# Masked softmax of three attention kinds: add, maximum and scaling in one VectorE instruction per token tile

## Chip, cores and metric

One core of one Trainium2 chip. The metric is the device time of one execution in microseconds. The whole network below is one launch; no other core works.

## What is computed

Twelve residual sublayers on 256 tokens of width 1024, then three of a second block. Four of them hold causal attention with eight heads each: two MLA layers, one differential layer and one layer with dilated heads. Cut to what matters here:

```python
# MLA (two layers), 8 heads
sc = einsum('bqhd,bkhd->bhqk', qb, kb) * scale
p = softmax(where(mask, sc, -inf), axis=-1)
# differential attention (one layer), 8 heads with two maps each
p = softmax(where(mask, sc, -inf), axis=-1)
a = p[:, :, 0] - lam * p[:, :, 1]
# dilated heads (one layer), per pattern, merged by denominators
m = max(s, axis=-1);  p = exp(s - m[..., None]);  l = sum(p, axis=-1)
```

A fifth attention, over a memory of 256 tokens, has no mask. Between attentions stand feed-forward layers and one state-space layer. Each sublayer of the first block also needs a "modulation" row, a product of a condition vector with a weight matrix of 12 MB.

## The kernel before, in words

Activations lie with features on partitions and the 256 tokens along the free axis; weights stream from HBM in blocks of 1 MB through four buffers. Products are kept accurate by splitting weight and activation in two halves: ScalarE rounds a weight block (`whi`, L703), VectorE takes the remainder (`wlo`, L1115), and TensorE does three matmuls per tile (L1818). The feed-forward layers consist of little else.

**The heads.** Each attention runs as a pipeline over heads, written out by hand on four engines, one program per engine in program order, tied by semaphores. For head h:

- TensorE makes the scores in one bank of PSUM per map (L2052): 128 queries by 128 keys for the first token tile, 128 by 256 for the second, 384 columns in all.
- VectorE's `maxima(h)` (L1407) adds the mask and moves the scores to the buffer `prob` in SBUF (L1418, one instruction of 384 columns per map), takes the row maximum of each token tile (L1421, two per map), and multiplies all maxima of the head by minus the scale (L1423). Between these steps it waits for its own last result (`link`). Then it signals `maxed`.
- ScalarE takes exp(scale · score + bias) of each tile (L739) and, but for dilated heads, the row sums.
- VectorE's `normal(h)` (L1425) takes the reciprocal of the sums (L1433) and scales the tiles (L1437); differential heads also scale by lambda (L1435) and combine two maps (L1441); dilated heads first multiply by a table with row sums (L1430).
- TensorE transposes the result (L2063), ScalarE copies it (L703), TensorE multiplies it with the values (L2079), and `output` on VectorE takes the head out of PSUM (L1453, L1457, L1460).

VectorE goes through the heads in the order `maxima(i)`, `normal(i-1)`, `output(i-4)`; TensorE in the order scores(i), transposes(i-2), values(i-3), where scores(i) wait for `maxed` of head i-2:

```python
for i in range(heads + 4):
    if i < heads: maxima(i)
    if 1 <= i <= heads: normal(i - 1)
    if i >= 4: output(i - 4)
```

**The modulation.** GpSimd works through the modulation matrix of the next sublayer in 16 units of half a row block. A unit is a small tick (L651), three scalings (L660) and three additions (L665), each on 128x512 in SBUF; in the MLA layers VectorE does the first two row blocks itself. The sum goes to ScalarE (`mod_hi`), then VectorE (`mod_lo`, L1396), then TensorE. These wait in the output projection of the same layer, in each engine's program order: on VectorE `mod_lo` stands behind the remainder of the next layer's first weight block (L1115) and ahead of the residual sums (L1242).

**Weight loads** are issued by SyncE in order; a load waits until TensorE has used the block that lay in its buffer.

Of the kernel before, what the change touches and what calls it, by code (L numbers as in the profile page):

```python
# [26 lines left out]
ALU = mybir.AluOpType  # L27
AX = mybir.AxisListType.X
# [12 lines left out]
LN_EPS, RMS_EPS = 1e-5, 1e-6  # L41
ALPHA = (2.0 * DEPTH) ** 0.25
NEG = -1e30
HALF = 1024
SLOT = 2 * HALF
RAW = 4
CW = P + S
# [308 lines left out]
def program(nc, plan, A, out, first, second):  # L356
# [4 lines left out]
    with ctx:  # L361
# [46 lines left out]
        unit, mask = at("unit", [P, P], room(4 * P), F32R), at("mask", [P, P], room(4 * P), F32R)  # L408
# [30 lines left out]
        prob = at("prob", [P, 4, HALF], o_z)  # L439
        probT = at("probT", [P, 2, 512], o_s1 + 4 * 12 * S)  # L440
        stat = at("stat", [P, 4, 16], room(256))
# [29 lines left out]
        ps = ctx.enter_context(nc.psum_tensor("ps", [P, 8, 512], F32))  # L471

        def kc(name, lo=0, hi=None):
            o, w = first[1][name]
            return K1[:, o + lo:o + (w if hi is None else hi)]

        def kc2(name, lo=0, hi=None):
            o, w = second[1][name]
            return K2[:, o + lo:o + (w if hi is None else hi)]
# [22 lines left out]
        def score_bank(h, m=0, maps=1):  # L502
            return 4 + h % 2 if maps == 1 else 4 * (1 - h % 2) + m
# [21 lines left out]
        s = {k: sem(k) for k in SEMS}  # L525
# [167 lines left out]
        def _(act):  # L693
# [34 lines left out]
            def attend(n, heads, scale, kind):  # L728
                maps = 2 if kind == "diff" else 1
                full = kind == "xatt"  # L730
                width = 512 if full else CW
                tiles = ((0, S), (S, 2 * S)) if full else ((0, P), (P, CW))

                def exps(h):
                    act.wait_ge(s["maxed"], n["maxed"] + h + 1)
                    for m in range(maps):
                        for t, (a, b) in enumerate(tiles):
                            src = ps[:, 4 + h % 2, a:b] if full else prob[:, h % 4, m * width + a:m * width + b]
                            i = nc.scalar.activation(prob[:, h % 4, m * width + a:m * width + b], src, ACT.Exp,  # L739
                                                     bias=stat[:, h % 4, 4 + 2 * m + t:5 + 2 * m + t], scale=scale,  # L740
                                                     accum_out=None if kind == "dilated" else stat[:, h % 4, 8 + 2 * m + t:9 + 2 * m + t])
                    i.then_inc(s["exped"], 1)

                def turned(h):
                    act.wait_ge(s["turned"], n["turned"] + h + 1)
                    if h >= 2:
                        act.wait_ge(s["mixed"], n["mixed"] + h - 1)
                    copy(probT[:, h % 2, 0:width], ps[:, turned_bank(h), 0:width]).then_inc(s["turned_out"], 1)

                def rounded(h):  # L750
                    act.wait_ge(s["mixed"], n["mixed"] + h + 1)
                    if kind == "xatt":
                        copy(H_hi[:, 2 * h:2 * h + 2, :], ps[:, mixed_bank(h), :].rearrange("p (c n) -> p c n", c=2)).then_inc(s["mixed_hi"], 1)
                    else:
                        copy(H_hi[:, h, :], ps[:, mixed_bank(h), 0:S]).then_inc(s["mixed_hi"], 1)

                for i in range(heads + 4):
                    if i < heads:
                        exps(i)
                    if 2 <= i < heads + 2:  # L760
                        turned(i - 2)
                    if i >= 4 and kind in ("mla", "xatt"):
                        rounded(i - 4)
# [334 lines left out]
        def _(dve):  # L1098
            step = [0]

            def link(ins):

                step[0] += 1
                ins.then_inc(dve_step, 1)
                dve.wait_ge(dve_step, step[0])
# [293 lines left out]
            def attend(n, heads, scale, kind):  # L1399
                maps = 2 if kind == "diff" else 1  # L1400
                full = kind == "xatt"
                width = 512 if full else CW
                tiles = ((0, S), (S, 2 * S)) if full else ((0, P), (P, CW))

                dve.wait_ge(s["ax_ready"], n["ax_ready"])

                def maxima(h):  # L1407
                    b = h % 4
                    dve.wait_ge(s["scores"], n["scores"] + h + 1)
                    if h >= 4:  # L1410
                        dve.wait_ge(s["turned"], n["turned"] + h - 3)
                    if full:
                        link(nc.vector.tensor_reduce(stat[:, b, 0:2], ps[:, 4 + h % 2, :].rearrange("p (t k) -> p t k", t=2), AX, ALU.max))
                    else:
                        for m in range(maps):
                            src = ps[:, score_bank(h, m, maps), 0:CW]
                            mask = kc("causal") if kind != "dilated" else kc2("dil_add")
                            link(tt(prob[:, b, m * CW:(m + 1) * CW], src, mask, ALU.add))  # L1418
                        for m in range(maps):
                            for t, (x, y) in enumerate(tiles):  # L1420
                                i = nc.vector.tensor_reduce(stat[:, b, 2 * m + t:2 * m + t + 1], prob[:, b, m * CW + x:m * CW + y], AX, ALU.max)  # L1421
                        link(i)
                    ts(stat[:, b, 4:4 + 2 * maps], stat[:, b, 0:2 * maps], -scale, None, ALU.mult).then_inc(s["maxed"], 1)  # L1423

                def normal(h):  # L1425
                    b = h % 4
                    dve.wait_ge(s["exped"], n["exped"] + h + 1)
                    if kind == "dilated":
                        for t, (x, y) in enumerate(tiles):
                            i = stt(prob[:, b, x:y], prob[:, b, x:y], 1.0, kc2("dil_times", x, y), ALU.mult, ALU.mult,  # L1430
                                    accum_out=stat[:, b, 8 + t:9 + t])
                            link(i)
                    link(nc.vector.reciprocal(stat[:, b, 12:12 + 2 * maps], stat[:, b, 8:8 + 2 * maps]))  # L1433
                    if kind == "diff":
                        link(ts(stat[:, b, 14:16], stat[:, b, 14:16], tiny[:, 0:1], None, ALU.mult))  # L1435
                    for t, (x, y) in enumerate(tiles):
                        i = ts(prob[:, b, x:y], prob[:, b, x:y], stat[:, b, 12 + t:13 + t], None, ALU.mult)  # L1437
                    if kind == "diff":
                        link(i)
                        for t, (x, y) in enumerate(tiles):  # L1440
                            i = stt(prob[:, b, x:y], prob[:, b, CW + x:CW + y], stat[:, b, 14 + t:15 + t], prob[:, b, x:y],  # L1441
                                    ALU.mult, ALU.add)
                    i.then_inc(s["probs"], 1)

                def output(h):
                    if kind in ("mla", "xatt"):
                        dve.wait_ge(s["mixed_hi"], n["mixed_hi"] + h + 1)
                        if kind == "xatt":
                            r = slice(2 * h, 2 * h + 2)
                            tt(H_lo[:, r, :], ps[:, mixed_bank(h), :].rearrange("p (c n) -> p c n", c=2), H_hi[:, r, :].bitcast(F32), ALU.subtract)\  # L1450
                                .then_inc(s["mixed_out"], 1)
                        else:
                            tt(H_lo[:, h, :], ps[:, mixed_bank(h), 0:S], H_hi[:, h, :].bitcast(F32), ALU.subtract).then_inc(s["mixed_out"], 1)  # L1453
                        return
                    dve.wait_ge(s["mixed"], n["mixed"] + h + 1)
                    if kind == "diff":
                        nc.vector.tensor_copy(O1[:, h, :], ps[:, mixed_bank(h), 0:S]).then_inc(s["mixed_out"], 1)  # L1457
                    else:
                        r = slice(64 * (h % 2), 64 * (h % 2) + 64)
                        nc.vector.tensor_copy(O1[r, h // 2, :], ps[r, mixed_bank(h), 0:S]).then_inc(s["mixed_out"], 1)  # L1460

                for i in range(heads + 4):
                    if i < heads:
                        maxima(i)
                    if 1 <= i <= heads:
                        normal(i - 1)
                    if i >= 4:
                        output(i - 4)
# [961 lines left out]
```

## Time and profile before

| | us |
|---|---|
| three runs | 2978.69, 2987.21, 2991.61 |
| median of them | 2987.21 |
| profiled execution, its own time | 2985.24 |
| its span in the profile | 2983.5 |

The profiled execution has its own time, 1.7 us above the span from its first to its last recorded instruction. Busy shares of that span: TensorE 91%, VectorE 64%, GpSimd 49%, ScalarE 44%.

In the timeline and in the chain of waits a row begins with its start in us from the start of the span and its length. "x3" is three instructions merged in one row. The brackets of a timeline row give the idle time of the engine ahead of it and what ended it.

### The profile page before, as it was taken

To read this page: it belongs to the slowest core of one execution; us is meant where nothing else is said; L and a number is where in the kernel's file an instruction comes from. 1 tells how busy PE (TensorE), PEld (TensorE's weight loads), DVE (VectorE), ACT (ScalarE), POOL (GpSimd) and SP (SyncE) were. 2 spreads that over 40 slices of the span, in tenths; PEclk is the share of its full clock that TensorE was granted. 3 is DMA by queue.
4 is the path that set the end of the run, shared out by engine and by line. 5 is a ranking of instruction groups with operands and counts; after the bars stand their busy time and mean duration, and the time that the engine had idled before them with its cause. 6 is when DMAs were issued, how large, how long until landed. Compare 5 with 4: busy or idle time off the path is not lost.

```text
span 2983.5 us, 49727 instructions
## 1 busy us (share of the span) xinstructions
PE 2716.2 (91%) x20735; PEld 2603.8 (87%) x20735; DVE 1895.9 (64%) x2117; ACT 1302.7 (44%) x1508; POOL 1447.4 (49%) x1134
## 2 busy tenths in 40 slices
PE   3998699999995999999988999999879989789999
PEld 3998589999983899999985999999759989589998
DVE  6656866576558765766677665765776555684654
ACT  2435454454443544544555543544434434344443
POOL 0890949759486297594790198495370000000000
PEclk7999999999996899999999999999889989789999
DMA  7775557667662476676660576675535544134453
GB/s 278 257 257 171 189 170 266 224 217 267 212 220 98 157 266 225 218 266 213 227 206 5 184 263 240 205 265 214 184 131 197 188 140 147 51 113 142 148 181 122
DMA packets 357447, 576.24 MB, mean 193 GB/s; under 512 B 22271, under 2 KB 297914, under 8 KB 357178
## 3 DMA queue, kind: packets, MB, share of 16 engines
q1 hardware_dynamic: 357306, 574.29, 56.7%
q8 instruction: 97, 1.59, 0.2%
q14 instruction: 44, 0.36, 0.0%
HBM read 573.20 MB, written 1.05 MB: 192 GB/s over the span
## 4 chain that ended last, share of the span: by engine, by line
PE 74%; DVE 9%; POOL 8%; ACT 3%; issue 3%; DMA 2%; SPq 1%; POOLq 0%; DVEq 0%; ACTq 0%
PE ps L1818 61%; POOL mod_acc L665 5%; PE ps L1868 4%; POOL mod_w L660 2%; PE ps L1876 1%; DVE wlo L1115 1%; ACT whi L703 1%; PE ps L2236 1%; DMA raw<-in_ffn_w_in_dram 1%; PE ps L1979 1%; PE ps L1974 1%; PE ps L1933 1%; DMA mod_w<-in_w_mod_dram 1%; DVE z L1242 1%; SPq L615 0%
## 5 line engine op out<-in xcount | busy, mean ns | idle before, releaser
L1115 DVE TENSOR_TENSOR wlo<-raw,whi 128x2048 fp32r<-128x2048 f32 x387 | 977.4, 2528 | 587.1 <-ACT whi L703 585.6
L1818 PE MATMUL ps<-H_hi,whi 128*128 128x256 f32 x3776 | 1076.9, 285 | 36.8 <-issue 17.5
L1818 PE MATMUL ps<-H_lo,whi 128*128 128x256 f32 x3776 | 1072.0, 284 | 0.0
L1818 PE MATMUL ps<-H_hi,wlo 128*128 128x256 f32 x3776 | 1071.7, 284 | 0.0
L703 ACT ACTIVATE whi<-raw 128x2048 fp32r<-128x2048 f32 (+1 forms) x402 | 760.0, 1892 | 633.6 <-DMA raw<-in_ffn_w_out_dram 244.2
L665 POOL TENSOR_TENSOR mod_acc<-mod_acc,mod_w 128x512 f32<-128x512 f32 x450 | 799.3, 1803 | 0.0
L1818 PEld LDWEIGHTS ps<-H_hi,whi 128*128 128x128 f32 x3776 | 728.3, 193 | 44.2 <-issue 34.1
L1818 PEld LDWEIGHTS ps<-H_lo,whi 128*128 128x128 f32 x3776 | 728.3, 193 | 1.2 <-issue 1.0
L1818 PEld LDWEIGHTS ps<-H_hi,wlo 128*128 128x128 f32 x3776 | 728.3, 193 | 0.0
L1818 PE MATMUL ps<-A_hi,whi 128*128 (+1 forms) x1880 | 536.8, 286 | 18.0 <-DVE wlo L1115 17.8
L1818 PE MATMUL ps<-A_hi,wlo 128*128 (+1 forms) x1880 | 534.4, 284 | 0.0
L1818 PE MATMUL ps<-A_lo,whi 128*128 (+1 forms) x1816 | 516.4, 284 | 0.0
L651 POOL TENSOR_TENSOR pool_tick<-cond 128x1 f32<-128x1 f32 x168 | 125.7, 748 | 785.5 <-DVE ax L1167 607.7
L660 POOL TENSOR_SCALAR mod_w<-mod_w,cond 128x512 f32<-128x512 f32 x450 | 458.7, 1035 | 0.0
L1818 PEld LDWEIGHTS ps<-A_hi,whi 128*128 128x128 f32 x1880 | 363.5, 193 | 21.8 <-issue 20.3
L1818 PEld LDWEIGHTS ps<-A_hi,wlo 128*128 128x128 f32 x1880 | 363.2, 193 | 0.0
L1818 PEld LDWEIGHTS ps<-A_lo,whi 128*128 128x128 f32 x1816 | 351.1, 193 | 0.5
L677 POOL TENSOR_TENSOR cross<-cross 128x512 f32<-128x512 f32 x4 | 6.7, 1679 | 535.6 <-DVE cross L1735 535.6
L1374 DVE TENSOR_TENSOR A_lo<-am,A_hi 128x512 f32 (+1 forms) x99 | 101.1, 1021 | 213.0 <-ACT A_hi L703 212.8
L822 ACT ACTIVATE sg<-ps 128x512 f32<-128x512 f32 x99 | 59.0, 596 | 354.7 <-PE ps L1818 324.3
L1868 PE MATMUL ps<-H_hi,whi 128*128 128x256 f32 x480 | 146.2, 330 | 21.5 <-ACT H_hi L809 14.2
L1868 PE MATMUL ps<-H_hi,wlo 128*128 128x256 f32 x480 | 142.8, 324 | 0.0
(364 smaller groups left out, 2893.6 us busy)
## 6 DMA issues: line engine op xcount, KB each, us to landing
raw<-in_ffn_w_in_dram SPq DMA_DIRECT2D x176, 1024.0 KB, 5.2
mod_w<-in_w_mod_dram SPq DMA_DIRECT2D x180, 768.0 KB, 5.6
raw<-in_ffn_w_out_dram SPq DMA_DIRECT2D x88, 1024.0 KB, 4.9
raw<-in_w_gate_up_dram SPq DMA_DIRECT2D x22, 1024.0 KB, 5.1
raw<-in_ssm_w_in_dram SPq DMA_DIRECT2D x20, 1024.0 KB, 8.0
raw<-in_w_in_dram SPq DMA_DIRECT2D x14, 1024.0 KB, 5.0
raw<-in_diff_w_in_dram SPq DMA_DIRECT2D x12, 1024.0 KB, 7.2
raw<-in_w_down_dram SPq DMA_DIRECT2D x11, 1024.0 KB, 4.9
```

The lines of the kernel that those rows point to most:

```text
L651: nc.gpsimd.tensor_tensor(pool_tick[:, 2 * k + half:2 * k + half + 1], cond[:, 0:1], cond[:, 0:1], ALU.add)
L660: nc.gpsimd.tensor_scalar(w[:, r], w[:, r], cond[:, k:k + 1], 1.0, ALU.mult, ALU.mult).then_inc(pool_step, 1)
L665: added = nc.gpsimd.tensor_tensor(total[:, r], total[:, r], w[:, r], ALU.add)
L703: return nc.scalar.activation(dst, src, ACT.Copy)
L822: nc.scalar.activation(sg[:, i // 2 % 2], ps[:, bank(p):bank(p) + 2, 0:S], ACT.Silu)\
L1115: tt(wlo[b % RAW][:, r], raw[b % RAW][:, r], whi[b % RAW][:, r].bitcast(F32), ALU.subtract).then_inc(w_lo, 1)
L1242: stt(z[:, c, :], ybank(g, c), gw[:, c:c + 1], ax[:, c, :], ALU.mult, ALU.add).then_inc(s["z_ready"], 1)
L1374: tt(A_lo[:, r, :], am[:, j % 2], A_hi[:, r, :].bitcast(F32), ALU.subtract).then_inc(s["a_lo"], 1)
L1818: m = pe.matmul(out, l, r, start=first and i == 0, stop=last and i == 2, skip_group_check=rest)
L1868: pe.matmul(ps[:, bank(g.p + i) + c, 0:S], w[(g.b + i) % RAW][:, r], H_hi[:, k, :], start=k == 0 and w is whi, stop=False)
L1876: m = pe.matmul(ps[:, bank(g.p + i) + c, 0:S], whi[(g.b + i) % RAW][:, r], H_lo[:, k, :], start=False, stop=k == DC - 1)
L1933: m = pe.matmul(ps[0:6, 7, :], pick[:, 5 - j:11 - j], x[:, j // 3, r], start=j == 0 and x is not mod_lo, stop=j == 5 and x is mod_lo)
```

## The change

For MLA, differential and dilated heads, each map and each token tile gets one custom VectorE instruction in place of its share of three. `tensor_tensor_reduce` writes (score + mask) · (-scale) to `prob` and the minimum of what it wrote, started from 3e38, to the place from which ScalarE reads its bias. ScalarE then takes exp(-1.0 · prob + bias), which is the same value as before. A head with one map thus has two instructions where it had four, a differential head four where it had seven. The waits of VectorE for its own results between them are gone, and the row maxima are no longer kept. The memory attention keeps its old steps.

```diff
--- before.py
+++ after.py
@@ -41,6 +41,7 @@
 LN_EPS, RMS_EPS = 1e-5, 1e-6
 ALPHA = (2.0 * DEPTH) ** 0.25
 NEG = -1e30
+FAR = 3e38
 HALF = 1024
 SLOT = 2 * HALF
 RAW = 4
@@ -737,7 +738,7 @@
                         for t, (a, b) in enumerate(tiles):
                             src = ps[:, 4 + h % 2, a:b] if full else prob[:, h % 4, m * width + a:m * width + b]
                             i = nc.scalar.activation(prob[:, h % 4, m * width + a:m * width + b], src, ACT.Exp,
-                                                     bias=stat[:, h % 4, 4 + 2 * m + t:5 + 2 * m + t], scale=scale,
+                                                     bias=stat[:, h % 4, 4 + 2 * m + t:5 + 2 * m + t], scale=scale if full else -1.0,
                                                      accum_out=None if kind == "dilated" else stat[:, h % 4, 8 + 2 * m + t:9 + 2 * m + t])
                     i.then_inc(s["exped"], 1)
 
@@ -1411,16 +1412,14 @@
                         dve.wait_ge(s["turned"], n["turned"] + h - 3)
                     if full:
                         link(nc.vector.tensor_reduce(stat[:, b, 0:2], ps[:, 4 + h % 2, :].rearrange("p (t k) -> p t k", t=2), AX, ALU.max))
-                    else:
-                        for m in range(maps):
-                            src = ps[:, score_bank(h, m, maps), 0:CW]
-                            mask = kc("causal") if kind != "dilated" else kc2("dil_add")
-                            link(tt(prob[:, b, m * CW:(m + 1) * CW], src, mask, ALU.add))
-                        for m in range(maps):
-                            for t, (x, y) in enumerate(tiles):
-                                i = nc.vector.tensor_reduce(stat[:, b, 2 * m + t:2 * m + t + 1], prob[:, b, m * CW + x:m * CW + y], AX, ALU.max)
-                        link(i)
-                    ts(stat[:, b, 4:4 + 2 * maps], stat[:, b, 0:2 * maps], -scale, None, ALU.mult).then_inc(s["maxed"], 1)
+                        ts(stat[:, b, 4:4 + 2 * maps], stat[:, b, 0:2 * maps], -scale, None, ALU.mult).then_inc(s["maxed"], 1)
+                        return
+                    for m in range(maps):
+                        for t, (x, y) in enumerate(tiles):
+                            mask = kc("causal", x, y) if kind != "dilated" else kc2("dil_add", x, y)
+                            i = nc.vector.tensor_tensor_reduce(prob[:, b, m * CW + x:m * CW + y], ps[:, score_bank(h, m, maps), x:y], mask,
+                                                               -scale, FAR, ALU.add, ALU.min, stat[:, b, 4 + 2 * m + t:5 + 2 * m + t])
+                    i.then_inc(s["maxed"], 1)
 
                 def normal(h):
                     b = h % 4
```

## Rows read from the trace of the kernel before

**Rows 1.** the page, chain that ended last, share of the span by engine
```profile
PE 74%; DVE 9%; POOL 8%; ACT 3%; issue 3%; DMA 2%; SPq 1%; POOLq 0%; DVEq 0%; ACTq 0%
```

**Rows 2.** chain of waits, first MLA layer, its end: start us, us, what
```profile
386.45 3.78 POOL mod_acc L665 x3
...
390.32 2.78 ACT mod_hi_att L703
...
393.12 0.04 DVE mod_lo L1396
```

**Rows 3.** the same view, second MLA layer
```profile
2216.95 3.77 POOL mod_acc L665 x3
```

**Rows 4.** timeline, differential layer, VectorE: start us, us, what
```profile
909.20 0.23 DVE L1435 TENSOR_SCALAR stat<-stat,tiny 128x2 f32<-128x2 f32 x1
...
914.44 1.06 DVE L1435 TENSOR_SCALAR stat<-stat,tiny 128x2 f32<-128x2 f32 x1
...
917.97 1.14 DVE L1418 TENSOR_TENSOR prob<-ps,K 128x384 f32<-128x384 f32 x2
...
924.08 1.14 DVE L1418 TENSOR_TENSOR prob<-ps,K 128x384 f32<-128x384 f32 x2
```

**Rows 5.** timeline, differential layer, GpSimd
```profile
909.26 0.22 POOL L651 TENSOR_TENSOR pool_tick<-cond 128x1 f32<-128x1 f32 x1 [5.68 <-DMA mod_w<-in_w_mod_dram]
...
915.43 0.20 POOL L651 TENSOR_TENSOR pool_tick<-cond 128x1 f32<-128x1 f32 x1
```

**Rows 6.** timeline, differential layer, TensorE
```profile
953.41 0.90 PE L2063 MATMUL ps<-K,prob 128*128 128x128 f32 x3 [4.11 <-DVE prob L1441]
```

**Rows 7.** timeline, dilated heads, TensorE
```profile
2558.09 0.90 PE L2063 MATMUL ps<-K,prob 128*128 128x128 f32 x3 [1.12 <-DVE prob L1437]
...
2560.87 0.90 PE L2063 MATMUL ps<-K,prob 128*128 128x128 f32 x3 [0.30 <-DVE prob L1437]
...
2579.42 0.90 PE L2063 MATMUL ps<-K,prob 128*128 128x128 f32 x3 [0.65 <-DVE prob L1437]
```

**Rows 8.** windows, dilated heads: us, busy of PE PEld DVE ACT POOL, PEclk, DMA
```profile
2570.00:2575.00 5.00, 5.00 (x16) 2.77 (x15) 4.13 (x19) 2.11 (x6) 0.00 (x0) 0.50 0.01 2
```

**Rows 9.** groups by line and shape, VectorE, dilated heads: busy us, mean ns
```profile
L1418 DVE TENSOR_TENSOR prob<-ps,K 128x384 f32<-128x384 f32 x8 | 4.4, 556 | 6.0 <-PE ps L2052 6.0
L1430 DVE SCALAR_TENSOR_TENSOR prob<-prob,K 128x256 f32<-128x256 f32 x8 | 3.4, 424 | 0.3
...
L1421 DVE TENSOR_REDUCE stat<-prob 128x1 f32<-128x256 f32 x8 | 3.3, 409 | 0.0
...
L1421 DVE TENSOR_REDUCE stat<-prob 128x1 f32<-128x128 f32 x8 | 2.3, 286 | 0.3
L1430 DVE SCALAR_TENSOR_TENSOR prob<-prob,K 128x128 f32<-128x128 f32 x8 | 2.3, 285 | 0.0
L1423 DVE TENSOR_SCALAR stat<-stat 128x2 f32<-128x2 f32 x8 | 1.4, 169 | 0.3
...
L1430 DVE DVE_READ_ACCUMULATOR prob<-prob,K 128x1 f32 x16 | 1.3, 82 | 0.0
```

**Rows 10.** the same view, differential layer
```profile
L1423 DVE TENSOR_SCALAR stat<-stat 128x4 f32<-128x4 f32 x8 | 3.7, 463 | 0.3
```

**Rows 11.** the same view, first MLA layer
```profile
L1423 DVE TENSOR_SCALAR stat<-stat 128x2 f32<-128x2 f32 x8 | 4.5, 558 | 0.3
```

**Rows 12.** timeline, VectorE, both MLA layers after the heads
```profile
390.00 2.37 DVE L1115 TENSOR_TENSOR wlo<-raw,whi 128x2048 fp32r<-128x2048 f32 x1 [5.46 <-ACT whi L703]
...
2213.84 2.55 DVE L1115 TENSOR_TENSOR wlo<-raw,whi 128x2048 fp32r<-128x2048 f32 x1 [6.00 <-ACT whi L703]
```

**Rows 13.** timeline, GpSimd, both MLA layers after the heads
```profile
386.42 3.81 POOL L665 TENSOR_TENSOR mod_acc<-mod_acc,mod_w 128x512 f32<-128x512 f32 x3
...
2196.83 2.12 POOL L660 TENSOR_SCALAR mod_w<-mod_w,cond 128x512 f32<-128x512 f32 x3
...
2212.87 4.08 POOL L660 TENSOR_SCALAR mod_w<-mod_w,cond 128x512 f32<-128x512 f32 x3
```

## The prediction

> **What bounds the kernel now.** I read the chain of waits first, since the change touches VectorE and the question is where VectorE stands on the path. Over the whole span it holds 9% of the chain, GpSimd 8%, TensorE 74% [rows 1]. Then I followed the chain through the four stretches that the change touches. They have three different limits.
>
> In the first MLA layer the chain does not go through the heads at all. GpSimd's units of the modulation run back to back; the last additions end at 390.23, ScalarE rounds the sum at 390.32, VectorE takes it up at 393.12 [rows 2], and the residual sums follow. The second MLA layer ends the same way, with GpSimd done at 2220.7 [rows 3]. What VectorE does for a head there lies beside GpSimd.
>
> In the differential layer VectorE sets the pace: the last wait of TensorE there, 4.11 us, is for VectorE's L1441 [rows 6]. But VectorE waits for GpSimd in turn. L1435 takes 0.23 us at 909.20 [rows 4], where GpSimd has been idle for 5.68 us [rows 5], and 1.06 us at 914.44; it then ends at 915.50 [rows 4], just after GpSimd has finished an instruction and begun its next tick at 915.43 [rows 5]. So it lands at the end of a GpSimd instruction; I read L1423 and the rest of `normal` in the same way. Heads and units run in step: heads begin at 917.97 and 924.08, 6.11 us apart [rows 4], units at 909.26 and 915.43, 6.17 apart [rows 5]. The mask addition does not wait: two of them take 1.14 us beside GpSimd [rows 4], and one 0.556 where GpSimd is idle [rows 9].
>
> In the dilated layer GpSimd is idle and TensorE is the limit in the middle: 5.00 us busy of 5.00, at a granted clock of 0.50, which is 1.2 GHz [rows 8]. Once the third scores are made it waits for VectorE only at the first two transposes, 1.12 and 0.30 us, and at the seventh, 0.65 us [rows 7].
>
> **The change, part by part.** *The instruction itself.* No row shows it. The nearest is L1430, a two-operand instruction with a row sum: 0.424 us for 128x256, 0.285 for 128x128, and 0.082 for each read of the accumulator [rows 9]. So one map costs 0.424 + 0.285 + 2 x 0.082 = 0.87 us. Removed per map are 0.556 + 0.409 + 0.286 = 1.25, and per head the scaling, 0.17 unhindered: 1.42 for a head with one map [rows 9]. The saving is 0.55 us per head there, and 2 x 1.25 + 0.17 - 2 x 0.87 = 0.93 per differential head. Bounds of a map: 0.70, if it costs only the two reductions; 1.25, if it costs all that it replaces. I take 0.87, as L1430 is nearest in form.
>
> The Vector Engine (DVE) Microarchitecture Reference of the Trainium skill, section "Points that are easy to get wrong", warns that a scalar-tensor-tensor instruction with two non-bf16 SBUF sources runs at half throughput. L1430 has such sources and takes 0.424 us where the one-source reduction of the same length takes 0.409 [rows 9], so the trace doesn't bear it out; carried over to the new instruction it is the half-rate rival below.
>
> *Dilated layer.* Here a saving per head counts only where TensorE waits. Four of eight maxima stand on the path: the first three delay the first two transposes, the last delays the seventh. Three times 0.55 is 1.65, but TensorE has only 1.12 + 0.30 = 1.4 to give back before its own work closes up; the seventh gives 0.55 of its 0.65 [rows 7]. Sum: -1.9 us. The other four heads are worth nothing: TensorE covers them, and if that cover went, each would be worth its 0.55 at most.
>
> *Differential layer.* The maxima of two heads run before GpSimd's units begin (the first L1435 starts at 909.20 [rows 4], the units at 909.26 [rows 5]) and save 0.93 each: -1.9. The heads that run in step with GpSimd save nothing: VectorE arrives earlier and waits for the same end of a GpSimd instruction. What leaves the path for good is the scaling L1423, itself from SBUF to SBUF: eight take 3.7 us [rows 10], unhindered 8 x 0.17, so 2.3 us of waiting goes. Sum: -4.2 us. Bounds: 0, if all is given back to GpSimd; 8 x 0.93 + 2.3 = -9.7, if nothing is. ScalarE's exponentials and TensorE's scores follow the signal as before; after the heads the final norm, VectorE's reciprocals and the projection wait on this end, and the modulation is done early, so the whole gain passes on.
>
> *MLA layers.* The heads end earlier: 0.55 plus the waiting in L1423, which takes 0.558 instead of 0.169 [rows 9, 11], is 0.94 a head, up to 7.5 us a layer; by itself worth nothing, as GpSimd ends last. But it moves what follows. The remainder of the next layer's first block, L1115, now begins at 390.00 in the first MLA layer [rows 12], when GpSimd's last additions (386.42 plus 3.81) are practically over [rows 13]. Its load waits for TensorE's first output block, so it comes forward with the heads, load on SyncE, rounding on ScalarE and remainder on VectorE, and falls onto GpSimd's last unit. Behind them wait the rounding of the modulation and `mod_lo`, which GpSimd holds back anyway. The second MLA layer shows the price, since there it already does: L1115 at 2213.84 [rows 12] lies in three scalings that take 4.08 us, where three take 2.12 a little earlier [rows 13]. So GpSimd ends 2.0 us later in the first layer: +2.0. In the second the collision is there already: 0. Bounds: 0 to +2.0 in the first, -2.0 to +2.0 in the second, by one L1115 more or less on GpSimd.
>
> *The rest.* The scale of the exponential is a constant either way: 0. The dropped waits for its own results are not counted, nor that neighbouring durations overlap a little. The memory attention is unchanged.
>
> Sum: -1.9 - 4.2 + 2.0 = -4.1 us, against the profiled execution's own 2985.24 (span 2983.5 and 1.7 around it): 2981.1. The median of the runs shown, 2987.21, lies 2.0 above that execution, and the mean of all four is 2985.7; from there it is 2981.6. I forecast 2982.
>
> **The rivals.** *The new instruction waits for GpSimd* (slower). It would act as L1435 does. Place: the 24 instructions of the six differential heads beside GpSimd, each waiting w. They cost 24 w against savings of 9.7 + 1.9 = 11.6, so it turns slower at w = 0.48. L1435 at 914.44 waits 1.06 - 0.23 = 0.83 [rows 4]; instructions behind one another wait for one GpSimd instruction each, of 2.12 / 3 = 0.7 or 3.81 / 3 = 1.27 us [rows 13], so about 0.8 as well: 19.2 - 11.6 = +7.6. The MLA heads then end at about the old time or later, and their +2.0 falls away. Time: 2993. Against it: the mask addition has the same operands, PSUM and SBUF, and does not wait [rows 4].
>
> *The full VectorE saving arrives.* The differential layer gives 9.7, the dilated one 1.9, and two MLA layers 7.5 each: -26.6, so 2959. It needs GpSimd not to be the last in the MLA layers, against which the chain there speaks [rows 2, 3].
>
> *Half rate.* Another pass over 384 columns, at (0.424 - 0.285) / 128 us a column [rows 9], is 0.42 a map, so a map costs 1.29 for 1.25. Left are the unhindered scaling, 0.13 a head with one map and 0.09 a differential head, and the 2.3 us of waiting: 4 x 0.13 + 2 x 0.09 + 2.3 = 3.0, against +2.0: 2985. This is also the case where the instruction doesn't deliver what it says.
>
> *The dilated layer gets the full clock,* 2.4 GHz, as TensorE's pauses shrink. Then VectorE is the limit of the middle heads. From the second to the seventh transposes are five rounds, (2579.42 - 2560.87) / 5 = 3.7 us each [rows 7]; VectorE works 4.13 / 5.00 of that [rows 8], 3.1, less 0.55: 2.5. Six rounds times 1.2 is -7 more: 2975. Against it: TensorE is already busy without a pause at 0.50 [rows 8].
>
> **How the numbers follow.** Forecast 0.69, GpSimd wait 0.09, full saving 0.06, half rate 0.07, full clock 0.09. One measurement of this kernel can tell about 0.5%, 15 us, from no change; the runs shown are spread over 13 us themselves. Faster by more than that: the full saving, a third of the full clock, and a spread of runs on the forecast, 0.12. Slower: a third of the GpSimd wait and the spread, 0.05. Same: 0.83. The range takes the forecast's own bounds (0 to -9.7 in the differential layer, 2.0 either way in each MLA layer), the full clock and the GpSimd wait, and half the spread of runs at either end: 2968 to 2994. Outside it lies the full saving.
>
> **What would show it.** Right: the new instruction at about 0.42 and 0.28 us with a short accumulator read behind it, unmoved beside GpSimd; L1423 left only in the memory attention; heads of the differential layer still about 6.1 us apart while GpSimd works; the last transposes there some 4 us earlier; in the first MLA layer L1115 within GpSimd's last unit and that unit 2 us longer. Wrong: durations of the new instruction that jump where GpSimd is busy; a chain in the MLA layers that passes through the heads; a granted clock of 1.00 in the dilated heads; or GpSimd's units getting shorter because VectorE asks less of them.

## The result and the profile after

The changed kernel takes 2968.83 us (median of 15 runs, 2958.95 to 2977.84), the kernel before 2982.67 in the same session (15 runs): a ratio of 0.995, 95% interval 0.9935 to 0.9964, so 10.7 to 19.4 us less, 13.8 by the medians. The forecast was a gain of 4.1; the measured time lies just inside its range, 2968 to 2994. The profiled execution took 2967.22 (span 2965.4).

The instruction is what the forecast took it for. Groups by line and shape, VectorE, dilated heads of the changed kernel; the last number ahead of the second bar is the mean in ns:

```profile
L1420 DVE CUSTOM_DVE_ANT_0 prob<-ps,K 128x256 f32<-128x256 f32 x8 | 3.4, 420 | 0.0
...
L1420 DVE CUSTOM_DVE_ANT_0 prob<-ps,K 128x128 f32<-128x128 f32 x8 | 2.3, 291 | 9.0 <-PE ps L2051 9.0
...
L1420 DVE DVE_READ_ACCUMULATOR2_ANT stat<- 128x1 f32 x16 | 1.3, 84 | 0.0
```

And the same view of the differential layer, where GpSimd works beside it:

```profile
L1436 DVE TENSOR_SCALAR prob<-prob,stat 128x256 f32<-128x256 f32 x8 | 9.0, 1120 | 0.0
...
L1420 DVE CUSTOM_DVE_ANT_0 prob<-ps,K 128x256 f32<-128x256 f32 x16 | 6.6, 415 | 0.0
...
L1420 DVE CUSTOM_DVE_ANT_0 prob<-ps,K 128x128 f32<-128x128 f32 x16 | 4.5, 281 | 1.7 <-PE ps L2051 1.7
```

One map costs 0.420 + 0.291 + 2 x 0.084 = 0.88 us (forecast 0.87), and it does not get longer beside GpSimd (0.415 and 0.281), while L1436, from SBUF to SBUF, takes 1.12 there. So the half-rate rival and the rival that waits for GpSimd both fall. Carried over to this instruction, the rule of the Trainium skill named in the prediction (Vector Engine (DVE) Microarchitecture Reference, "Points that are easy to get wrong") would have meant an estimated 1.29 a map; the rule is for two sources in SBUF, and with one of the two in PSUM the 0.88 shows none of it.

**First MLA layer, after the heads.** The chain there runs through GpSimd as before [rows 2]:

```profile
386.66 3.68 POOL mod_acc L666 x3
...
390.42 2.77 ACT mod_hi_att L704
...
393.22 0.04 DVE mod_lo L1397
```

The timelines of SyncE, GpSimd, ScalarE, VectorE and TensorE in the same stretch, put in order of time:

```profile
356.61 22.34 SPq L606 DMA_DIRECT2D mod_w<-in_w_mod_dram  x4
...
364.75 5.87 POOL L666 TENSOR_TENSOR mod_acc<-mod_acc,mod_w 128x512 f32<-128x512 f32 x3
...
366.35 6.42 DVE L1116 TENSOR_TENSOR wlo<-raw,whi 128x2048 fp32r<-128x2048 f32 x2 [1.38 <-ACT whi L704]
...
370.58 2.24 POOL L652 TENSOR_TENSOR pool_tick<-cond 128x1 f32<-128x1 f32 x1
...
379.00 1.06 SPq L599 DMA_DIRECT2D raw<-in_ffn_w_in_dram  x2
...
386.18 1.91 ACT L704 ACTIVATE whi<-raw 128x2048 fp32r<-128x2048 f32 x1 [18.05 <-DMA raw<-in_ffn_w_in_dram]
...
386.62 3.70 POOL L666 TENSOR_TENSOR mod_acc<-mod_acc,mod_w 128x512 f32<-128x512 f32 x3
...
388.12 4.36 DVE L1116 TENSOR_TENSOR wlo<-raw,whi 128x2048 fp32r<-128x2048 f32 x1 [15.35 <-ACT whi L704]
...
396.63 0.59 PE L1932 MATMUL ps<-mod_hi_att,pick 128*6 128x512 f32 x1 [12.39 <-DVE mod_lo L1397]
```

Read it from the top. The last transposes of the heads begin at 360.3 now (before 373.2; 1.8 of the difference lie ahead of the first scores), so TensorE is no longer what the next layer's first load waits for. But on SyncE that load stands behind four loads of the modulation, which GpSimd paces until 378.95. That end is 48.1 us after the first scores, where run 2 below, with the old heads, has 43.5: the two remainders directly behind the heads (366.35) come forward with them and hit GpSimd ahead of that load, additions of 5.87 us for 3.78 and a tick of 2.24 for 0.19. The next layer's load goes out at 379.00, together with the last of them, and ScalarE gets its block only at 386.18. The remainder L1116 is ready at 388.12 and takes 4.36 us, to 392.5, which is 2.2 after GpSimd has ended at 390.32. This third remainder waits for GpSimd; GpSimd's additions (3.70) are not held up.

**Differential layer.** TensorE's transposes of four heads in the changed kernel (the bracket is the wait before them):

```profile
925.34 0.90 PE L2062 MATMUL ps<-K,prob 128*128 128x128 f32 x3 [3.19 <-DVE prob L1440]
...
931.67 0.90 PE L2062 MATMUL ps<-K,prob 128*128 128x128 f32 x3 [2.56 <-DVE prob L1440]
...
937.83 0.90 PE L2062 MATMUL ps<-K,prob 128*128 128x128 f32 x3 [2.39 <-DVE prob L1440]
...
944.00 0.90 PE L2062 MATMUL ps<-K,prob 128*128 128x128 f32 x3 [3.99 <-DVE prob L1440]
```

The same of the kernel before, three transposes that did not stand among its rows:

```profile
930.33 0.90 PE L2063 MATMUL ps<-K,prob 128*128 128x128 f32 x3 [2.35 <-DVE prob L1441]
...
938.87 0.90 PE L2063 MATMUL ps<-K,prob 128*128 128x128 f32 x3 [4.94 <-DVE prob L1441]
...
947.11 0.90 PE L2063 MATMUL ps<-K,prob 128*128 128x128 f32 x3 [4.47 <-DVE prob L1441]
```

After, the heads follow one another by 6.33, 6.16 and 6.17 us. Before, two of them took 8.54 and 8.24. In the first of these two rounds the scaling L1423 took 1.01 us and the two L1441 2.63 (0.17 and 1.49 in the round before).

**Dilated layer.** TensorE's first scores and the wait ahead of the third ones in the kernel before:

```profile
2552.87 0.93 PE L2052 MATMUL ps<-KN,QN 64*128 64x128 f32 x8 [0.73 <-issue]
2555.33 1.65 PE L2052 MATMUL ps<-KN,QN 64*128 64x128 f32 x4 [1.53 <-DVE stat L1423]
```

TensorE's waits in the changed kernel, from the first scores on:

```profile
2539.98 0.93 PE L2051 MATMUL ps<-KN,QN 64*128 64x128 f32 x8 [0.73 <-issue]
2541.72 0.92 PE L2051 MATMUL ps<-KN,QN 64*128 64x128 f32 x4 [0.80 <-DVE stat L1420]
2544.14 0.55 PE L2062 MATMUL ps<-K,prob 128*128 128x128 f32 x3 [1.50 <-DVE prob L1436]
2546.15 0.90 PE L2062 MATMUL ps<-K,prob 128*128 128x128 f32 x3 [0.16 <-DVE prob L1436]
2568.59 0.67 PE L2286 MATMUL ps<-QN,KN 128*128 128x256 f32 x2 [0.61 <-DVE O L1459]
```

Counted from the first scores, the first transposes come at 4.16 and 6.17 (before 5.22 and 8.00, [rows 7]), and the wait before the seventh is gone. The windows of the changed kernel (us, busy PE, PEld, DVE, ACT, POOL, then the granted clock) at 21 to 30 us after the first scores:

```profile
2561.00:2566.00 5.00, 4.96 (x17) 2.41 (x16) 3.92 (x20) 1.67 (x4) 0.00 (x0) 0.56 0.00 0
2566.00:2570.00 4.00, 3.39 (x19) 2.50 (x19) 2.13 (x5) 1.64 (x3) 0.00 (x0) 1.00 0.00 0
```

and of the kernel before, at 28 to 33 us after them:

```profile
2581.00:2586.00 5.00, 4.39 (x16) 2.71 (x15) 2.10 (x6) 1.24 (x3) 0.00 (x0) 0.50 0.00 0
```

The clock is back at 1.00 (2.4 GHz) from 25.4 us on after, from 36.2 before. So the last heads and the retention matmuls behind them run faster as well.

### The profile page after: what moved, and what is told of

The parts are those of the page before. It is cut to its first block, busy times and chain, and to the rows that moved or that the text cites. A ratio compares the mean times of both kernels' runs of the same rounds, so it can differ in the third digit from the quotient of the medians.

```text
span 2965.4 us, 49735 instructions
## 1 busy us (share of the span) xinstructions
PE 2702.7 (91%) x20735; PEld 2592.0 (87%) x20735; DVE 1870.5 (63%) x2125; ACT 1301.8 (44%) x1508; POOL 1444.3 (49%) x1134
## 4 chain that ended last, share of the span: by engine, by line
PE 73%; DVE 9%; POOL 9%; ACT 3%; issue 3%; DMA 2%; SPq 1%; POOLq 0%; DVEq 0%; ACTq 0%
PE ps L1817 60%; POOL mod_acc L666 5%; PE ps L1867 4%; POOL mod_w L661 2%; DVE wlo L1116 2%; PE ps L1875 2%; ACT whi L704 1%; PE ps L2235 1%; DMA raw<-in_ffn_w_in_dram 1%; PE ps L1932 1%; PE ps L1973 1%; PE ps L1978 1%; POOL pool_tick L652 1%; DVE z L1243 1%; DMA mod_w<-in_w_mod_dram 1%
## 5 line engine op out<-in xcount | busy, mean ns | idle before, releaser
L1116 DVE TENSOR_TENSOR wlo<-raw,whi 128x2048 fp32r<-128x2048 f32 x387 | 984.4, 2546 | 606.6 <-ACT whi L704 604.8
L652 POOL TENSOR_TENSOR pool_tick<-cond 128x1 f32<-128x1 f32 x168 | 132.0, 786 | 780.5 <-DVE ax L1168 602.4
L661 POOL TENSOR_SCALAR mod_w<-mod_w,cond 128x512 f32<-128x512 f32 x450 | 447.9, 1011 | 0.0
L1375 DVE TENSOR_TENSOR A_lo<-am,A_hi 128x512 f32 (+1 forms) x99 | 101.4, 1024 | 214.6 <-ACT A_hi L704 214.6
```

Source lines behind the costliest of these rows:

```text
L652: nc.gpsimd.tensor_tensor(pool_tick[:, 2 * k + half:2 * k + half + 1], cond[:, 0:1], cond[:, 0:1], ALU.add)
L661: nc.gpsimd.tensor_scalar(w[:, r], w[:, r], cond[:, k:k + 1], 1.0, ALU.mult, ALU.mult).then_inc(pool_step, 1)
L1116: tt(wlo[b % RAW][:, r], raw[b % RAW][:, r], whi[b % RAW][:, r].bitcast(F32), ALU.subtract).then_inc(w_lo, 1)
L1375: tt(A_lo[:, r, :], am[:, j % 2], A_hi[:, r, :].bitcast(F32), ALU.subtract).then_inc(s["a_lo"], 1)
```

## The experiments

Sizes of single stages are read from profiles, from one landmark on TensorE to another, as total times move by several us with the clock in stretches that no edit touches. The landmarks: MLA, first scores to first pick of the modulation (after: 330.88 to 396.63, 65.75 us); differential, first scores to the first matmul of the projection; dilated, first scores to the first mean of the final norm.

**1 to 3. One kind of layer alone.** The new instruction where `kind in NEW`, and the old code elsewhere:

```
+NEW = ("mla",)        # ("diff",)   ("dilated",)
+                    if kind not in NEW:
+                        (the mask additions, maxima and scaling of before)
+                        return
-  scale=scale if full else -1.0
+  scale=-1.0 if kind in NEW else scale
```

> The new instruction in the two MLA layers alone. Theory A (SyncE's order: the next layer's first load stays behind the modulation's last loads, so in the first MLA layer nothing is lost, and in the second GpSimd's last unit loses the remainder that lay in it): 2 to 4 us faster, all of it in the second MLA layer; in both layers the last remainder ends with GpSimd's last unit. Theory B (the forecast: the remainder comes forward onto GpSimd's last unit): 2 us slower. Theory C (the heads count): 15 us faster. If the change moves the clock of the dilated layer only through that layer's own heads, its heads stay some 34 us at a granted clock of 0.50 here.

> The new instruction in the differential layer alone. Theories A and B: 4 to 5 us faster, the heads still about 6.1 us apart beside GpSimd. Theory C (nothing is given back to GpSimd): 9.7 us faster. If the 2.6 us that the changed kernel gained ahead of the heads were due to the change, 7 us faster; if they were chance, they are missing here or lie elsewhere.

> The new instruction in the dilated layer alone. Theory B (only the four waits of TensorE count): 1.9 us faster, and the heads some 34 us at a granted clock of 0.50 as in the kernel before. Theory D (the clock comes back earlier when the heads have fewer pauses): 4 to 6 us faster, with some 20 us at 0.50. If the clock's stretch there is a matter of chance, this run shows 34 us and gains 2.

Measured: MLA alone 0.9978 (0.9963 to 0.9993), 6.6 us; differential alone 0.9976 (0.9964 to 0.9988), 7.2 us; dilated alone 0.9985 (0.9970 to 0.9999), 4.5 us. All three are faster, and theory C's 15 us in the MLA layers lies outside the interval. Each interval is about 4 us wide to either side, so that the three add up to 18.3 against 13.8 for the whole change says nothing. By stages:

| stage, us | old heads | new heads |
|---|---|---|
| MLA (both layers of each profile) | 64.57, 67.56; 67.50, 67.45; 67.49, 67.36; 64.51, 67.32 | 65.75, 65.45; 65.60, 65.64; 65.64, 65.56 |
| differential | 68.95, 72.48, 71.46, 74.01, 68.48: mean 71.1 | 64.15, 65.48, 66.88, 64.30, 61.41, 64.21: mean 64.4 |
| dilated | 41.53, 41.54, 39.95, 39.95: mean 40.7 | 36.09, 36.09, 36.08, 36.53, 36.86, 36.09: mean 36.3 |

(Old heads in MLA: the kernel before, runs 2, 3 and 12. New: the changed kernel, runs 1 and 5. The other rows take every profile up to run 12 that has that kind of heads, without runs 4, 10 and 11.)

With the old heads, six of eight MLA layers take 67.3 to 67.6 us and two 64.5; with the new, all take 65.5 to 65.8. The first layer of the profile that the forecast was read from is one of the two. Both are first layers, so there it is two of four; all four second layers are of the longer kind. What the other six look like, in the kernel of run 2:

```profile
357.31 18.10 SPq L607 DMA_DIRECT2D mod_w<-in_w_mod_dram  x4
...
375.18 6.19 POOL L662 TENSOR_SCALAR mod_w<-mod_w,cond 128x512 f32<-128x512 f32 x3
...
379.10 6.14 SPq L600 DMA_DIRECT2D raw<-in_ffn_w_in_dram  x2
...
384.08 1.91 ACT L705 ACTIVATE whi<-raw 128x2048 fp32r<-128x2048 f32 x1 [6.82 <-DMA raw<-in_ffn_w_in_dram]
...
385.25 4.08 POOL L662 TENSOR_SCALAR mod_w<-mod_w,cond 128x512 f32<-128x512 f32 x3
...
386.03 2.73 DVE L1117 TENSOR_TENSOR wlo<-raw,whi 128x2048 fp32r<-128x2048 f32 x1 [5.82 <-ACT whi L705]
...
399.40 0.59 PE L1944 MATMUL ps<-mod_hi_att,pick 128*6 128x512 f32 x1 [5.93 <-DVE mod_lo L1398]
```

Here the load goes out 3.7 us after the last modulation load (375.41), has the DMA engines to itself and is rounded 5.0 us after its issue. The remainder starts at 386.03 inside GpSimd's scalings, which take 4.08 us for 2.03, and GpSimd ends 2 us later. The two remainders ahead of it had already hit the unit before, whose scalings take 6.19.

So what counts is how many of the three remainders behind the heads hit GpSimd, at some 2 us each: all three in the six layers of 67.3 to 67.6; two in the six with the new heads, where the third comes too late, and in the two of 64.5. In those two GpSimd's units lie 2 us or more earlier against the first scores (one begins 5.5 us after them in the kernel before, 7.7 in run 2), a difference that arises ahead of the heads, which the change does not touch.

In the differential layer each of the five profiles with the old heads has two to five rounds above 7 us; in the six with the new heads none is above 6.6.

**4. The scaling alone taken out of the kernel before.**

```
-  link(tt(prob[...], src, mask, ALU.add))
+  link(stt(prob[...], src, scale, mask, ALU.mult, ALU.add))
-  i = nc.vector.tensor_reduce(stat[maxima], ..., AX, ALU.max)
-  ts(stat[biases], stat[maxima], -scale, None, ALU.mult).then_inc(s["maxed"], 1)
+  i = nc.vector.tensor_reduce(stat[biases], ..., AX, ALU.max, negate=True); i.then_inc(s["maxed"], 1)
```

> The kernel before without the small scaling of the maxima: the mask addition multiplies by the scale as well, the maximum is written negated, the exponential has the scale 1; the addition and the maxima stay two passes. If the gain in the differential layer is mostly the scaling's waiting for GpSimd (theory A and B), this kernel has 2.3 us and more of the 4.2 there, so 2.5 to 4 us of that layer; in the dilated layer 3 to 4 times 0.17, 0.6 us. In the MLA layers the heads end 0.56 us a head earlier, half of what the new instruction gives: by theory A 0 to 3.5 us, by theory B 2 us lost. Together 3 to 7 us faster by A. If it is as fast as the changed kernel, the single pass is worth nothing.

Measured: 0.9976 (0.9962 to 0.9990), 7.2 us, half of what the whole change gives. The differential stage is 66.92, so about 4 of the mean gain of 6.7 there come from the scaling; none of its heads is over 6.8 us behind the one before. The MLA stages are 65.51 and 65.46, as with the new instruction: heads that end 6 us earlier are enough. The dilated stage is 38.54.

**5 and 6. What holds the remainder in the MLA layers.** Two edits of SyncE's order in the changed kernel:

```
  # 5: the second block's load held until GpSimd's last unit but one is done
+ if st.kind == "ffn" and i == 1 and steps[steps.index(st) - 2].kind == "mla":
+     sp.wait_ge(mod_used[0], DC * (st.args[0] + 1))
  # 6: the first block's load ahead of the last modulation load
+ if st.kind == "mla" and unit == (DC - 1, 1):
+     load(blocks[-1] + 1)
```

> The changed kernel, with the load of the second block of the layer behind each MLA layer held on SyncE until GpSimd has released its last unit but one. Theory A2 (two loads together): in the changed kernel the heads are over early, so the loads of the next layer's first two blocks go out together and share the DMA engines; the first lands about 9 us after its issue (379.00 to 388.12 for the remainder) and its remainder misses GpSimd's scalings. With the second load held, the first lands after 7 us, its remainder starts at about 386 within GpSimd's last unit, as in most MLA layers with the old heads, and GpSimd ends 2.1 us later in each of the two layers: 4 us slower than the changed kernel, 10 faster than the kernel before. If it is the order on SyncE alone that spares GpSimd (A), nothing changes against the changed kernel.

> The changed kernel, with the load of the next layer's first block put ahead of the last load of the modulation on SyncE in the MLA layers. Theories A and A2: the load is issued at about 373 instead of 379, the remainder starts at about 381 within a unit of GpSimd, and GpSimd ends 2 us later in each MLA layer: 4 us slower than the changed kernel. This is the collision that the forecast priced at 2.0 us a layer. If the collision costs nothing, or the remainder fits a gap of GpSimd, no difference.

Measured for 5: 0.9949 (0.9929 to 0.9968), the time of the changed kernel; stages 65.64 and 65.56. Theory A2 falls. The load, alone now, still takes its time, since it still goes out with the last modulation load:

```profile
379.92 0.33 SPq L606 DMA_DIRECT2D mod_w<-in_w_mod_dram  x1
380.29 5.90 SPq L599 DMA_DIRECT2D raw<-in_ffn_w_in_dram  x2
...
387.15 1.91 ACT L706 ACTIVATE whi<-raw 128x2048 fp32r<-128x2048 f32 x1 [17.86 <-DMA raw<-in_ffn_w_in_dram]
...
389.09 4.67 DVE L1118 TENSOR_TENSOR wlo<-raw,whi 128x2048 fp32r<-128x2048 f32 x1 [15.00 <-ACT whi L706]
```

Measured for 6: 0.9963 (0.9947 to 0.9979), 4.2 us behind run 5 on the same chip by the ratios (the intervals overlap); stages 67.32 and 67.43, 3.6 us more together. All three remainders hit GpSimd again, and the chip shows the price that the forecast named:

```profile
379.68 2.65 DVE L1120 TENSOR_TENSOR wlo<-raw,whi 128x2048 fp32r<-128x2048 f32 x1 [5.16 <-ACT whi L708]
...
380.13 2.24 POOL L656 TENSOR_TENSOR pool_tick<-cond 128x1 f32<-128x1 f32 x1
```

A tick that takes 0.19 us elsewhere takes 2.24. So it is the place on SyncE behind the last modulation load (theory A) that spares GpSimd.

**7 to 9. GpSimd's last unit given to VectorE.** In the MLA layers:

```
  # 7 on the changed kernel, 8 on the kernel before
  pool:  if st.kind != "mla" or (k, half) != (DC - 1, 1): modulate(sub, k, half)
  dve:   modulate(after.args[0] + 1, DC - 1, 1)   # ahead of the third remainder
  # 9: 7, and the rounding of the modulation ahead of the block's on ScalarE and VectorE
```

> The changed kernel, with GpSimd's last unit of the modulation in each MLA layer done by VectorE instead (one scalar-tensor-tensor instruction behind the two remainders that follow the heads). If GpSimd alone sets the end of these layers and VectorE is free there, GpSimd ends at about 386.5 instead of 390.3 (its last unit of 5.8 us goes, less one wait of 2 us for VectorE): 3 to 4 us a layer, 6 to 8 together, 20 to 22 us faster than the kernel before. If the heads or the output projection are close behind GpSimd, less.

> The kernel before with the same move of GpSimd's last unit to VectorE. There VectorE comes free some 10 us later, and the unit lies behind remainders that end at 384.5. If the earlier heads count only where GpSimd is no longer last, this gains less than the move does on the changed kernel: 0 to 4 us against the kernel before, where it gains 6 to 8 on the changed one.

> The changed kernel with GpSimd's last unit in each MLA layer moved to VectorE, and the rounding of the modulation put ahead of the next layer's first block on ScalarE and VectorE. The move alone ended GpSimd 6 to 8 us earlier and brought only 2.6 us from the heads' first scores to the modulation's picks (62.7 and 63.3 us after 65.6), because ScalarE took up the block's rounding first, which waited for its load (388.64). If that order is what held it, the rounding now starts at about 387.2 and the picks come at about 59.5 us after the first scores: 6 us less than in the changed kernel in each layer, 12 together, some 26 us faster than the kernel before. If the block is needed as early as the picks, 2 to 5 us together.

Measured: 0.9952 (0.9936 to 0.9968) for 7, 0.9969 (0.9957 to 0.9982) for 8, 0.9936 (0.9912 to 0.9959) for 9. In 7 GpSimd does end 6 to 8 us earlier and the stages are 62.71 and 63.27, 5.2 us less together, but in the total it is not measurably faster than the changed kernel (the interval leaves room for some 5 us either way), and 8, on the kernel before, gains 9 us: the opposite of what was expected of the pair. There the stages are 63.65 and 61.43: the unit given away took the collision out of GpSimd's end. In 9 the picks come at 61.53 and 61.43, but what counts are the residual sums L1247, and VectorE now has the block's remainder ahead of them:

```profile
385.63 2.64 DVE L1144 SCALAR_TENSOR_TENSOR mod_acc<-mod_w,cond,mod_acc 128x1536 f32<-128x1536 f32 x1 [10.71 <-DMA mod_w<-in_w_mod_dram]
391.16 3.36 DVE L1404 TENSOR_TENSOR mod_lo<-mod_acc,mod_hi_att 128x3072 fp32r<-128x3072 f32 x1 [2.89 <-ACT mod_hi_att L705]
394.44 2.29 DVE L1120 TENSOR_TENSOR wlo<-raw,whi 128x2048 fp32r<-128x2048 f32 x1
396.64 0.87 DVE L1247 SCALAR_TENSOR_TENSOR z<-ps,gw,ax 128x256 f32<-128x256 f32 x2
```

They start 63.6 us after the first scores (333.04), 2.0 earlier than in the changed kernel (396.49 less 330.88, 65.6), not 6. Run 9 beats the kernel before by 19 us; whether it beats the changed kernel its interval does not tell.

**10 and 11. GpSimd taken off.**

```
+ if k > 0 and slim:   # st.kind in ("mla", "diff")
+     pieces = [slice(i, i + 8) for i in range(0, MODU, PIECE)]
```

> The kernel before with GpSimd taken off: in the MLA and differential layers each of its units but the first of a sum works on 8 of every 512 columns, so most of the modulation of the layers behind is left out. The heads then set the pace. To be compared with the next kernel alone.

> The changed kernel with the same part of the modulation left out. Without GpSimd nothing of VectorE's saving is given back: if VectorE is the limit of the heads, 0.93 for each of eight differential heads, 7.4 us, and 0.55 for each of eight heads in two MLA layers, 8.8 us, and with 4.4 us in the dilated layer some 20 us less than the kernel named before it; and no remainder waits or is waited for, so the MLA gain comes through the heads alone. If TensorE or ScalarE is the limit there, less than 10.

Most of the modulation is missing from what these two compute, so they are compared with each other alone. Measured: 2921.38 us (0.9796, 0.9769 to 0.9823) and 2899.26 us (0.9718, 0.9692 to 0.9745), 22.1 apart by the medians. The stages go from 53.31 to 48.54 and 54.05 to 47.29 (MLA), 52.09 to 43.63 (differential) and 41.36 to 36.09 (dilated). Without GpSimd the MLA heads are on the path, and the differential ones give 8.5. So in the real kernel GpSimd does take part of the saving back.

**12. The last five dilated heads alone.**

```
-  if kind not in NEW:
+  if not (kind in NEW and h >= 3):      # NEW = ("dilated",)
```

> The new instruction in the dilated layer for the last five heads alone. In all profiles so far the clock of these heads is back at 25.5 to 27 us after the first scores with the new instruction and at 29.5 to 36 without it; without it TensorE pauses 0.65 us (0.45 without the scaling) before the seventh transposes. If that late pause is what keeps the clock down, the clock is back by 27 to 29 us here, though the first waits are as before (first transposes at 5.2 us). If the early pauses decide, it comes back at 32 to 36 as with the old heads.

One execution, 2971.30 us. The early waits are as before, the late one is gone, and the clock is back at 29.4 us, the stage 38.58:

```profile
2545.25 0.90 PE L2074 MATMUL ps<-K,prob 128*128 128x128 f32 x3 [1.12 <-DVE prob L1448]
2548.02 0.90 PE L2074 MATMUL ps<-K,prob 128*128 128x128 f32 x3 [0.30 <-DVE prob L1448]
2571.13 0.67 PE L2298 MATMUL ps<-QN,KN 128*128 128x256 f32 x2 [0.62 <-DVE O L1471]
```

Ends of the stretch at 0.50 (1.2 GHz), counted from the first scores: 36.2, 36.2, 32.2 and 32.2 us with the old heads, where TensorE pauses 0.65 before the seventh transposes; 29.4 without the scaling (pause 0.45); 29.4 here (no pause); 25.4 to 26.9 in six profiles with the new instruction in all heads; 35.9 and 25.4 in runs 10 and 11. The stretch also begins at different points, 2.1 to 3.0 us after the first scores in some profiles and 4.9 to 5.2 in others, with either kind of heads. By its length it is 27.3 us here, no shorter than in runs 2 and 8 with the old heads (the others 34.1, 34.1 and 30.7) and in run 4, and 20.5 to 23.9 in all seven with the new instruction. So it is shown that the new instruction in all heads shortens the stretch; that it does so through TensorE's pauses is argued, and run 12 does not show that the late one decides.

## Why the prediction was wrong

By stages the change is worth -2.2 us (MLA, both layers, means of the table), -6.7 (differential) and -4.4 (dilated): -13.3, against 13.8 measured. The forecast had +2.0, -4.2 and -1.9.

- **The instruction**: 0.87 a map forecast, 0.88 measured, unmoved beside GpSimd. Right.
- **MLA layers: the step that failed.** "Its load waits for TensorE's first output block, so it comes forward with the heads ... So GpSimd ends 2.0 us later in the first layer: +2.0. In the second the collision is there already: 0." The price of 2 us is right (runs 2 and 6). But the load does not come forward with TensorE: it stands behind the modulation's last load on SyncE, lands late, and its remainder waits for GpSimd instead of holding it up. So a collision goes where one was expected to come, in both layers unless it was missing before. That the heads themselves lie beside GpSimd was right, though they end 9 to 12 us earlier, counted from the first scores (29.6 and 29.7 in run 1, 38.5 to 41.5 with the old heads), where 7.5 was forecast as the most: run 1 gains 2.2 by stages in both layers together, and only without GpSimd (runs 10 and 11) do the heads set the end.
- **The one profile.** The forecast's first MLA layer, 64.57, is one of two cases, two of four first layers with the old heads; the second layers show only the other. Against this one profile the two layers give 0.9 us, against the mean 2.2. By the first layer alone the changed kernel is 1.2 longer, which has the forecast's sign, though GpSimd's last unit did not get longer.
- **Differential layer: the mechanism right, the size off.** The prediction priced the scaling's own waiting at 2.3 us and took the heads as 6.1 us apart. Two of them were 8.54 and 8.24, and with the new instruction none is over 6.4 in the changed kernel: 4.8 us against that profile, 6.7 against the mean. Run 4 shows that taking out the scaling, an instruction that waits for GpSimd, is enough to end the long rounds (4.2 of the 6.7, one profile); why only some rounds are long is not shown. The upper bound of 9.7 held (8.5 with GpSimd off).
- **Dilated layer: mis-sized, for two reasons.** The count began "once the third scores are made" and left out TensorE's wait before them, which falls from 1.53 to 0.80; by the seventh transposes 2.55 us are gained (26.55 to 24.00) where 1.9 was forecast. A part of that is the clock as well: it fell 4.9 us after the first scores here and 2.1 in the profile before; in run 6, where it fell at 2.2, 2.16 are gained (24.39). The other 2.9 of this pair of profiles (41.53 to 36.09) come behind them, from the clock. "TensorE covers them" held for the middle heads, at 0.50 in both kernels, but the rival of the full clock was priced for the middle and came true at the end.
- The forecast of no measurable change fell with these three; each of them erred to the same side. That the time still lies inside the range is luck: the lower end, 2968, is the full-clock rival's 2975 less half the spread of the runs, and the gain came about in other ways.

## What to carry to other kernels

Before a transfer is said to come forward with the engine it waits for, read what stands ahead of it on its queue: here the next wait in line was paced by GpSimd, and decided whether a collision came or went. Where engines run in step, look at every round of a loop and at every layer of a kind before one is taken as typical; the long rounds are what a shorter chain removes. And an instruction of almost no work can be half the gain, if it is the one that waits.

## What the runs showed of the hardware

- The custom instruction with one operand in PSUM and one in SBUF runs at the speed of a plain reduction (0.415 us for 128x256, 0.281 for 128x128) also while GpSimd works; a 128x2 scaling from SBUF to SBUF took 0.558 us beside GpSimd for 0.169 without [rows 9, 11]. The GPSIMD Engine Reference of the Trainium skill (section "Specifications") puts contention down to VectorE instructions in a two-port mode or with two SBUF inputs; an instruction with one SBUF input and one in PSUM is not among them, and the rows of the custom instruction agree.
- A VectorE subtraction of 128x2048 (2.29 us unhindered) either holds GpSimd up by 2 us (scalings 4.08 for 2.03, a tick 2.24 for 0.19) or waits itself (4.36 and 4.67, behind GpSimd's last additions). In the changed kernel and runs 1 and 5 the third remainder waited, all six times; why it gives way there is not shown. It is not that GpSimd was in its additions: earlier ones of the same layer grew from 3.78 to 5.87 us under a remainder.
- A load of 1024 KB issued right behind one of 768 KB on the same queue reached its reader 6.9 us after its issue (run 5), and 7.2 with a third load of 1024 KB behind it (the changed kernel); alone it took 5.0 (run 2).
